# Block 2 of a three-block layer: the third branch's projections beside the selected attention instead of beside the index

**Trace summary.** The page is one execution under the profiler, slowest core; times in us unless marked ns, Lnnn a source line. Parts: engine busy times, 40 slices in busy tenths (PEclk is TensorE's granted clock), DMA queues, the critical chain, the costliest instruction groups (busy, mean ns, idle before and its releaser), DMA issues.

```text
span 4467.9 us, 42690 instructions
## 1 busy us (share of the span) xinstructions
PE 4079.0 (91%) x18152; PEld 2752.8 (62%) x18152; DVE 1741.0 (39%) x3046; ACT 913.1 (20%) x1709; POOL 315.8 (7%) x392
## 2 busy tenths in 40 slices
PE   7999999889898897998889999988988898999999
PEld 3586555585754442663878889874666544574448
DVE  1003438640678799310432333343355322213102
ACT  2012222320324310220212211131112322110001
POOL 0000000010100001001001110020011000001110
PEclk9999999989899998569999999999988899999999
DMA  6002000121000000001121111102100000100201
GB/s 212 29 20 66 10 10 20 66 75 38 29 12 15 24 28 31 1 12 57 35 76 48 48 48 48 38 24 75 47 10 1 29 29 27 41 19 29 80 33 57
DMA packets 142303, 178.35 MB, mean 40 GB/s; under 512 B 7568, under 2 KB 125472, under 8 KB 141984
## 3 DMA queue, kind: packets, MB, share of 16 engines
q1 hardware_dynamic: 142112, 175.61, 11.8%
HBM read 163.02 MB, written 12.58 MB: 39 GB/s over the span
## 4 chain that ended last, share of the span: by engine, by line
PE 72%; DVE 13%; issue 8%; ACT 3%; DMA 2%; POOL 1%; SPq 0%; POOLq 0%; ACTq 0%; DVEq 0%
PE pg L272 60%; PE pss L272 5%; PE po L272 4%; PE pg L278 3%; DVE t L1427 2%; DVE t L1425 2%; DVE t L1549 1%; DVE t L1008 1%; DMA t<-in_w_in_dram 1%; POOL t L1875 1%; DMA t<-in_w_ada_dram 0%; DVE t L1562 0%; ACT t L2489 0%; DVE t L794 0%; DVE t L1865 0%
## 5 line engine op out<-in xcount | busy, mean ns | idle before, releaser
L272 PE MATMUL pg<-t,t 128*128 128x256 f32 (+4 forms) x13264 | 3266.4, 405 | 210.5 <-DMA t<-in_w_in_dram 44.3
L272 PEld LDWEIGHTS pg<-t,t 128*128 128x128 f32 (+1 forms) x13264 | 2108.4, 194 | 1125.5 <-issue 864.4
L272 PE MATMUL po<-t,t 128*128 128x64 f32 (+6 forms) x1880 | 347.2, 339 | 12.0 <-DVE t L2872 8.7
L272 PEld LDWEIGHTS po<-t,t 128*128 128x128 f32 (+4 forms) x1880 | 280.9, 211 | 122.6 <-issue 90.2
L278 PE MATMUL pg<-t,t 128*128 128x128 f32 x1270 | 219.7, 312 | 117.8 <-DVE t L1562 20.7
L272 PE MATMUL pss<-t,t 64*128 64x256 f32 (+10 forms) x1184 | 301.9, 457 | 21.5 <-DMA t<-in_w_ada_dram 21.0
L278 PEld LDWEIGHTS pg<-t,t 128*128 128x128 f32 x1270 | 172.1, 162 | 217.6 <-issue 51.9
L272 PEld LDWEIGHTS pss<-t,t 64*128 64x128 f32 (+4 forms) x1184 | 141.3, 186 | 188.1 <-issue 170.3
L1865 DVE TENSOR_TENSOR t<-t,pg 128x512 f32<-128x512 f32 x64 | 43.9, 685 | 408.3 <-PE pg L272 408.3
L2114 DVE TENSOR_TENSOR t<-t,pg 128x256 f32<-128x256 f32 x256 | 107.4, 420 | 219.6 <-PE pg L272 219.6
L1849 ACT ACTIVATE t<-pg 128x512 f32<-128x512 f32 x93 | 55.5, 597 | 643.2 <-PE pg L272 643.0
(11 more groups left out here) (280 smaller groups left out, 2156.2 us busy)
## 6 DMA issues: line engine op xcount, KB each, us to landing
t<-in_w_in_dram SPq DMA_DIRECT2D x65, 1024.0 KB, 5.3
t<-in_w_ff_dram SPq DMA_DIRECT2D x32, 1024.0 KB, 5.6
t<-in_w_ada_dram SPq DMA_DIRECT2D x12, 1024.0 KB, 9.7
t<-in_w_out_dram SPq DMA_DIRECT2D x12, 1024.0 KB, 5.1
t<-in_x_dram SPq DMA_DIRECT2D x16, 512.0 KB, 8.7
x_between<-t SPq DMA_DIRECT2D x2, 4096.0 KB, 15.4
t<-x_between SPq DMA_DIRECT2D x16, 512.0 KB, 8.6
t<-in_w_branch_dram SPq DMA_DIRECT2D x12, 512.0 KB, 3.4
```

Of the source, the lines that this page charges most:

```text
L272: ins = e.matmul(out, a, b, start=start and i == 0, stop=stop and i == n - 1, skip_group_check=True)
```

**Starting point.**

| | us |
|---|---|
| median of three runs | 4471.81 |
| lowest, highest | 4470.74, 4473.53 |
| profiled execution, its own time | 4469.14 |
| its span in the trace | 4467.9 |
| TensorE matmul (PE) busy | 4079.0 (91%) |
| VectorE (DVE) busy | 1741.0 (39%) |
| ScalarE (ACT) busy | 913.1 (20%) |
| GpSimd (POOL) busy | 315.8 (7%) |

**Reference program.**

```python
def second_block(x, ...):
    h = rms_norm(x, attn_norm_g)
    (a_q, a_k, a_v, i_q, i_k, i_w, b_uv, c_q, c_k, c_v, gates) = split_cols(h @ w_in)
    y_a = dsa_attention(a_q, a_k, a_v, i_q, layer_norm(i_k), i_w)   # 4 heads of 64; the index picks 256 keys a query
    y_b = chunked_sgu(*split(gelu(b_uv)), ...)
    y_c = diff_attention(c_q, c_k, c_v, lam, ...)                    # 4 heads, two softmaxes of 32 each
    g = sigmoid(gates).reshape(bsz, seq, 3, 1024)
    merged = (g[:, :, 0] * (y_a @ w_branch_a)
              + g[:, :, 1] * (y_b @ w_branch_b)
              + g[:, :, 2] * (y_c @ w_branch_c))
    x = x + merged @ w_out
    ...                                                              # then the MLP

def dsa_attention(q, k, v, q_idx, k_idx, w_idx):
    score = sum_h(w_idx * relu(q_idx @ k_idx.T)), causal
    sel = top_k(score, 256)
    return softmax(q @ k[sel].T) @ v[sel]
```

**Change tried.** The third branch (number 2, which takes the differential attention's output) leaves the strand beside the index. The index now has only the differential attention and the filler beside it; when both strands are planned, the selected attention is planned with that branch beside it, 1.2 of its steps to each step of the attention. The set `ready`, by which the selected attention waited in the plan for its inputs, goes.

```diff
--- before.py
+++ after.py
@@ -1201,7 +1201,6 @@
         self.kn = split(self.work[:, :], 128)
         self.off = [sum(range(1, i + 1)) * 128 for i in range(9)]
         self.mT = k.X
-        self.ready = set()
         self.parts = {}
 
 
@@ -1468,7 +1467,6 @@
         k.plan("dif", "out", i, k.side())
         if i < NT - 1:
             yield
-    b.ready.add("dif")
     yield
 
 
@@ -1894,20 +1892,11 @@
         yield from Dense("d2.aq", win[:, 0:256], k.H, 256, scale=0.125, out=half(b.aqT), side=lambda c, h: "act").plan(k)
         yield from Dense("d2.ak", win[:, 256:512], k.H, 256, out=half(b.akT)).plan(k)
         yield from Dense("d2.av", win[:, 512:768], k.H, 256, turned=False, out=lambda t: b.av[:, t, :]).plan(k)
-        b.ready.add("a")
         yield from branch(1, b.ybT, "w_branch_b_2", [("pre2.spilt",)], turned)
 
-    def beside():
-        yield from both(dif_plan(k), filler(), 2.0)
-        yield from branch(2, b.cqT, "w_branch_c_2", None, [("dif.oc", NT - 1), ("dif.oc", NT - 2)])
-
-    def selected():
-        yield from idx_plan(k)
-        while len(b.ready) < 2:
-            yield
-        yield from sel_plan(k)
     k.lean = 1
-    run(both(selected(), beside(), 2.4))
+    run(both(idx_plan(k), both(dif_plan(k), filler(), 2.0), 2.4))
+    run(both(sel_plan(k), branch(2, b.cqT, "w_branch_c_2", None, [("dif.oc", NT - 1), ("dif.oc", NT - 2)]), 1.2))
     k.lean = 0
     run(branch(0, b.aqT, "w_branch_a_2", None, [("sel.oc", NT - 1), ("sel.oc", NT - 2)], "m22"))
```

**Predicted.** VectorE's top-k was taken to pace the index and TensorE the selected attention with the moved branch. Index -18, attention with projections +69, branch 0 -4: 47 us slower, 4519 us, range 4497 to 4565.

**Outcome.** The kernel now needs 1.3% more time.

| | before | after |
|---|---|---|
| median, us | 4471.8 | 4531.9 |
| lowest to highest, us | 4470.74 to 4473.53 | 4530.41 to 4533.61 |
| ratio to before, 95% interval | | 1.0134 (1.0117 to 1.0152) |
| profiled execution, span, us | 4467.9 | 4532.4 |
| TensorE busy, us | 4079.0 | 4002.5 |

The change costs 60 us, while TensorE is busy 76.5 us *less*: it works at the high clock where it worked at the low one, and waits where it worked.

What follows compares the result with a forecast made beforehand.

Steps and rivals of the forecast that it cites:

- The third branch had been hidden beside the index: Index's last two query blocks: VectorE's top-k busy 156.50 of 173 us, 142.9 us of the branch's matmuls fit under it.
- The index would end 18 us sooner: End of the index: without 16 evictions (11 us) and some score waits, it ends about 18 us sooner, near 1768.
- The mix would earn the high clock: Selected attention interleaved with the third branch's projections: high clock as in differential attention (0.94), halving the attention to 85 us.
- Stalls of 12 us and a ramp of 3 us: Selected attention with the third branch: added to 85 + 143 = 228 us of TensorE work, making 243 us.
- 69 - 4 = 65: Attention's start to branch 0's end: attention with projections 243 us against 174 (+69), branch 0 saving perhaps 4 us.
- the branch's 143 us: Third branch's gate and output projections, moved beside the selected attention: 143 us of TensorE matmuls coming into the open.
- instead of 4: Branch 0 after the attention: starts at full clock instead of reaching it, saving perhaps 4 us.
- The way to end on the other side: Mix without stall or ramp (228 us), 26 us of TensorE idling between 2100 and 2200 us given back: 4478 us.

**Why the prediction came out right.**

The prediction said 47 us slower, 4519 us with a range of 4497 to 4565; 60 us slower and 4531.9 us were measured, inside the range.

**The third branch had been hidden beside the index.** This was the ground of the prediction, and it is the main cause of the result. With the branch left out altogether the kernel takes 4456.8 us against 4473.4 for the kernel before in the same comparison: some 140 us of its matmuls stood there at a price of 16.6 us, because VectorE's serial MAX8 and MATCH_REPLACE8 set the pace of that stretch (busy 156.5 of 173 us). After the change TensorE idles there, 75.06 and 85.20 us in two pieces, and the branch runs where TensorE is the bottleneck, at a price of 75.1 us (4531.9 - 4456.8). The two prices are 58.5 us apart, and the kernel before took 1.6 us less in the comparison of the result: together the 60 us.

**The index would end 18 us sooner.** It gained 16.3 us. The branch's 16 products on VectorE had taken 10.9 us there, and VectorE's waits in the score chains, which had queued behind dense matmuls, fell from 11.8 to 5.3 us. Right.

**The mix would earn the high clock, and that would halve the attention.** Right: alone the attention runs at a granted clock of 0.50, in the kernel before, where TensorE is busy 169.05 of 174 us, and also with the branch planned behind it, where it is busy 175.72 of 181; interleaved with the branch's 128x512 matmuls it has 0.96, and one head's three pieces of work fall from 9.37 to 4.91 us. This is worth 63 us, good to about 10: with the branch behind the attention instead of beside it, the kernel takes 4595.0 us (two runs, 21 us apart) against 4531.9. The Trainium skill, page "TensorE: Matmul & The Clock Gate", Part 1, says that the half clock is the default and that activity releases it. The idle stretch agrees (0.56 while TensorE waits for the index). That the attention alone stays at 0.50 with TensorE busy 97% of the time is told by the rows alone.

**Stalls of 12 us and a ramp of 3 us.** This is the term that was mis-sized. The way from the attention's start to the end of branch 0 grew by 77.1 us, from 317.0 to 394.1, where 69 - 4 = 65 had been forecast, and those 12 us are nearly all of the miss of 13. An estimate puts the term at 29 us instead of 15: of the 394.1 us, 89 are the attention (half of the 178.1 it took alone), 138.8 the branch (half of the 277.54 us that two took back to back) and 137.5 branch 0 (320 of the 378 matmuls that took 162.39 us). Two smaller terms partly cancel: the branch's 143 us came to 138.8, and branch 0 saved 1.4 us (137.5 against 138.91) instead of 4. What I had left out is a cost of bringing the two strands together: the branch's sigmoid and the attention's Exp use different tables on ScalarE, which loaded one 25 times in the attention's stretch, 1283 ns each, against once before. The loads stand on the way by which a PSUM bank comes free, and TensorE waited 17.5 us for the sigmoid that frees it. With the sigmoid replaced by a copy 24 of the loads are gone, the waits are 8.3 us and the kernel takes 4520.3 us, 11.6 less; the way is then 381.4 us, which by the same estimate leaves 16 us for stalls and ramp, about the 15 of the forecast. This could have been foreseen: the two functions stand in the code, and the trace before has a load of the same length where branch 0 begins. The Trainium skill, page "ScalarE: Activation LUTs", section "What ACT_TABLE_LOAD costs", gives about 1283 ns for a load, and the trace agrees to the nanosecond; of the drain of about 1380 ns that it adds for each switch nothing shows here, since the load at 1934.34 us starts 0.02 us after the instruction before it ends and the sigmoid follows 0.02 us after the load. The section "Table sets: the hidden batching unit" of the Trainium skill's page "ScalarE: Activation LUTs" says that a copy is in every set, and the run with the copy agrees: one load is left in that stretch.

**The way to end on the other side**, in which 26 us of later waiting before the output projection would be given back, did not happen: that wait was 25.66 us before and is 25.91 after, and has moved along with the end of branch 0.

**What to carry to other kernels.**

Work that stands beside a stage paced by another engine is nearly free there: ask first what the engine would do without it, and let it go only for a place where it is as well hidden. A higher clock for the new neighbour is a real gain, but it is capped by half of the neighbour's time (here 89 of 178 us), while the work brought in costs all of its own (138 us); moving only half of the branch, so that the two nearly balance, made the kernel 8 us faster (6 to 14 by the interval) where moving all made it 60 us slower. When two strands are interleaved, look at their ScalarE functions: here Exp and sigmoid use different tables, and each turn from one to the other brought a load of 1283 ns, on the way by which banks come free.

**What the runs showed of the hardware.**

TensorE at clock 0.50 need not be an idle TensorE: the selected attention alone held it busy 169.05 of 174 us at 0.50 in the kernel before, and 175.35 and 175.72 of 181 us, again at 0.50, with the third branch left out and with it put behind the attention; 128x512 matmuls put between its pieces brought 0.96 with the whole branch and still 0.95 with half of it. An ACT_TABLE_LOAD took 1283 ns in the mean of 25, with 0.02 us of idling on either side of the one shown.
